# MLP down projection with plain weight sums: no negations, other orders of the products and of the last norm

## The diff under test

The signs of the sums on the hidden side are set so that every weight sum is a plain sum. ScalarE's negations (`negate`) go. Adding transfers go from ten to eight in a half; loads of the block `b_one` are fewer, and two steps (6 and 7) are loaded as plain blocks. The products follow in another order, and for each half `sum_two` and `sum_one` come one behind the other ahead of VectorE's work on step 3; `add_part` moves ahead of the step's split. Parts of the result with the opposite sign are added with a negated scale. The last norm takes its row halves in another order. Three smaller edits lie elsewhere: a split of the `g_pg` weights is moved by one gate row and by one `embed`, the first `b_sum` loads are issued earlier, and five small matmuls on the identity are put ahead of a wait in the expert stage.

```diff
-        part_bank = [(near[0:2], far[0:2], near[0:2], near[2:4], near[0:2], near[2:4], near[0:2])
+        part_bank = [(near[0:2], far[0:2], near[2:4], near[2:4], near[0:2], near[0:2], near[0:2])
                      for near, far in ((gb, mb), (mb, gb))]
-        part_first = (True, True, False, True, False, False, False)
-        part_quarter = ((0, 0), (0, 0), (0, 1), (1, 1), (1, 1), (0, 1), (1, 0))
-        bank_before = (None, None, 0, None, 2, 3, 4)
+        part_first = (True, True, True, False, False, False, False)
+        part_quarter = ((0, 0), (0, 0), (1, 1), (0, 1), (0, 1), (1, 1), (1, 0))
+        bank_before = (None, None, None, 2, 0, 4, 5)
         S2, S1, S4 = 1, 2, 3
+        P_A11, P_A12, P_S1, P_S4, P_S2, P_S3, P_A22 = range(PARTS)
...
-        part_operand = (a11, a12, s_two[:, :, :], a11, a21, a12, a22)
+        part_operand = (a11, a12, a11, a12, s_two[:, :, :], a21, a22)
...
-            load_units(g_pgla, A["w_proj_gla_2"][0], 0)
...
+            load_unit(g_pgla, 0, A["w_proj_gla_2"][0], 0)
+            sp.wait_ge(summed, 2)
+            load_sums(0)
+            load_unit(g_pgla, 1, A["w_proj_gla_2"][0], 512)
...
-            sp.wait_ge(n_sd, rows_count(5, NT - 1))
-            load_sums(0)
...
             for h in range(HALVES):
                 for kc in range(2):
-                    pool.wait_ge(b_negated, NEGATED * h + kc + 1)
-                    add_block(h, kc, 1, b_sum[kc], weight_block(h, 1, 1, kc))
-                    add_block(h, kc, 2, b_sum[kc], weight_block(h, 0, 0, kc))
+                    pool.wait_ge(b_sum_in[kc], loaded(h, "sum", 1))
+                    add_block(h, kc, ADD_T1, b_sum[kc], weight_block(h, 0, 0, kc))
                 for kc in range(2):
-                    pool.wait_ge(b_negated, NEGATED * h + 3 + kc)
-                    add_block(h, kc, 3, (b_one[1], b_far)[kc], weight_block(h, 1, 1, kc))
+                    pool.wait_ge(b_one_in[kc], loaded(h, "one", 1))
+                    add_block(h, kc, ADD_T3, (b_one, b_far)[kc], weight_block(h, 1, 1, kc))
                 for kc in range(2):
-                    pool.wait_ge(b_negated, NEGATED * h + 5 + kc)
-                    add_block(h, kc, 4, w_stage[kc], weight_block(h, 1, 1, kc))
+                    pool.wait_ge(w_lo_done, step(h, 4 + kc))
+                    add_block(h, kc, ADD_T2, b_sum[kc], weight_block(h, 1, 1, kc))
                 for kc in range(2):
-                    pool.wait_ge(b_negated, NEGATED * h + 7 + kc)
-                    add_block(h, kc, 5, b_sum[kc], weight_block(h, 1, 0, kc))
+                    pool.wait_ge(w_lo_done, step(h, 8 + kc))
+                    add_block(h, kc, ADD_T4, b_sum[kc], weight_block(h, 1, 0, kc))
...
             act.wait_ge(pg_scale, 1)
-            for j in range(4):
+            for j in range(3):
                 gate_rows(0, j, 4 + j + 1)
             split_hi(g_pg.chunk0 + 3, 1)
+            gate_rows(0, 3, 8)
...
-            def negate(dst, src):
-
-                act.activation(dst[:, :, :], src[:, :, :], ACT.Copy, scale=-1.0).then_inc(b_negated, 1)
...
                 for n in range(PARTS - 2):
                     step_split_hi(h, 2 * n + 3)
                     part_split_hi(h, n + 2)
-                    if n == 0:
-                        act.wait_ge(w_lo_done, step(h, 2))
-                        act.wait_ge(b_added[0], loaded(h, "added", 2))
-                        negate(w_stage[0], b_sum[0])
                     step_split_hi(h, 2 * n + 4)
...
-                    elif n in (1, 2):
-                        act.wait_ge(w_lo_done, step(h, n + 3))
-                        negate(b_sum[n - 1], b_sum[n - 1])
...
             act.wait_ge(part_low, V_PARTS + PARTS * HALVES)
+            early_squares((0, 1))
             last_root_of(0)
+            step_split_hi(HALVES - 1, 13)
             last_root_of(1)
+            early_squares((2, 3))
...
             for j in range(NT):
+                if j == NT - 1:
+                    split_lo(g_pg.chunk0 + 3, 1)
                 embed(0, j)
                 final_gain(0, j)
-            split_lo(g_pg.chunk0 + 3, 1)
...
-                dve.scalar_tensor_tensor(xt, part_bank[h][n][j][:, :], mlp_scale[:, t:t + 1], xt, ALU.mult, ALU.add)\
+                scale = mlp_scale_less if u else mlp_scale
+                dve.scalar_tensor_tensor(xt, part_bank[h][n][j][:, :], scale[:, t:t + 1], xt, ALU.mult, ALU.add)\
                     .then_inc(out_dve, 1)
...
-                dve.tensor_tensor(s_two[:, :, :], a22, a21, ALU.subtract).then_inc(hid_summed, 1)
+                dve.scalar_tensor_tensor(s_two[:, :, :], a21, -1.0, a22, ALU.mult, ALU.subtract).then_inc(hid_summed, 1)
...
-                dve.tensor_tensor(a11, s_two[:, :, :], a11, ALU.add).then_inc(hid_summed, 1)
+                dve.scalar_tensor_tensor(a11, s_two[:, :, :], -1.0, a11, ALU.mult, ALU.subtract).then_inc(hid_summed, 1)
...
-                dve.tensor_tensor(a12, a12, s_two[:, :, :], ALU.subtract).then_inc(hid_summed, 1)
+                dve.scalar_tensor_tensor(a12, a12, -1.0, s_two[:, :, :], ALU.mult, ALU.subtract).then_inc(hid_summed, 1)
...
                 step_split_lo(h, 2)
                 sum_two(h)
+                sum_one(h)
                 for n in range(PARTS - 2):
+                    for j in range(2):
+                        add_part(h, n, j)
                     step_split_lo(h, 2 * n + 3)
                     part_split_lo(h, n + 2)
-                    add_part(h, n, 0)
+                    if n == 0:
+                        sum_four(h)
                     step_split_lo(h, 2 * n + 4)
-                    add_part(h, n, 1)
-                    if n == 0:
-                        sum_one(h)
-                    elif n == 1:
-                        sum_four(h)
...
+                    if first and r is None:
+                        for _ in range(5):
+                            pe.matmul(gb[2][:, 0:P], ident[:, :], ident[:, :], start=True, stop=True,
+                                      skip_group_check=True)
                     if first:
                         pe.wait_ge(valued, 1 if r is None else r * NT + 1)
```

More of the change, by code:

```diff
@@ L211, in two_blocks @@
         half_ms, root_bias = row_sums[:, 0, :], row_sums[:, 1, :]
-        mlp_scale = row_sums[:, 4, :]
+        mlp_scale, mlp_scale_less = row_sums[:, 4, :], row_sums[:, 5, :]
         r_place = small("r_place", [P, 2 * NT])
@@ L221, in two_blocks @@
         F = 53
-        xn_at = {1: 41, 2: F + 36, 6: F + 40}
+        xn_at = {1: 41, 2: F + 36, 5: F + 0, 6: F + 40}
         xn_at = {n: at(f"xn_{n}", page, [P, NT, D]) for n, page in xn_at.items()}
-        xn_at.update({n: xn_at[2] for n in (3, 4, 5)})
+        xn_at.update({n: xn_at[2] for n in (3, 4)})
         gain = at("gain", F + 48, [P, D])
@@ L387, in two_blocks @@
         part_lo = [at(f"part_lo{s}", F + 20 + 8 * s, [P, 8, 256], F32R) for s in range(2)]
-        b_one = [at(f"b_one{s}", F + 36 - 4 * s, [P, 4, 512]) for s in range(2)]
+        b_one = at("b_one", F + 32, [P, 4, 512])
         s_two = at("s_two", F + 36, [P, 8, 256])
@@ L425, in two_blocks @@
         squared = [at(f"squared{s}", F + 51 + s, [P, 512]) for s in range(3)]
-        mlp_squared = [at(f"mlp_squared{s}", F + 44 + 2 * s, [P, D]) for s in range(2)]
+        mlp_squared = [at(f"mlp_squared{s}", F + 36 + 2 * s, [P, D]) for s in range(2)]
         last_squared = at("last_squared", F + 0, [P, 2, NT, 512])
@@ L557, in taken @@
             return out_act if g.taker == "act" else out_dve
-        part_bank = [(near[0:2], far[0:2], near[0:2], near[2:4], near[0:2], near[2:4], near[0:2])
+        part_bank = [(near[0:2], far[0:2], near[2:4], near[2:4], near[0:2], near[0:2], near[0:2])
                      for near, far in ((gb, mb), (mb, gb))]
-        part_first = (True, True, False, True, False, False, False)
-        part_quarter = ((0, 0), (0, 0), (0, 1), (1, 1), (1, 1), (0, 1), (1, 0))
-        bank_before = (None, None, 0, None, 2, 3, 4)
+        part_first = (True, True, True, False, False, False, False)
+        part_quarter = ((0, 0), (0, 0), (1, 1), (0, 1), (0, 1), (1, 1), (1, 0))
+        bank_before = (None, None, None, 2, 0, 4, 5)
         S2, S1, S4 = 1, 2, 3
-        SUM_LOADS, STAGE_LOADS, ONE_LOADS, ADDS, NEGATED = 1, 2, 2, 5, 8
+        P_A11, P_A12, P_S1, P_S4, P_S2, P_S3, P_A22 = range(PARTS)
+        SUM_LOADS, ONE_LOADS, ADDS = 1, 1, 4
+        ADD_T1, ADD_T3, ADD_T2, ADD_T4 = 1, 2, 3, 4
         step_stage = (w_stage[0], w_stage[1], w_stage[0], w_stage[1], b_sum[0], b_sum[1], w_stage[0], w_stage[1],
-                      b_one[1], b_far, b_one[0], b_one[1], b_sum[0], b_sum[1])
+                      b_sum[0], b_sum[1], b_one, b_far, b_sum[0], b_sum[1])
         V_T3, V_K1, V_K2, V_S1, V_T2, V_S2, V_T1, V_S3, V_S4, V_T4 = range(1, 11)
@@ L588, in two_blocks @@
         v_stage = (w_stage[0], w_stage[1], v_sum, w_stage[0], v_b12, v_b22, v_sum)
```

(95 more changed lines are left out.)

## The program it belongs to

```python
def second_block(x, norm_mix, w_in, ..., w_out, norm_mlp, w_ff1, w_ff2, norm_final):
...
        x = x + mix @ w_out[layer]

        h2 = rms_norm(x, norm_mlp[layer])
        x = x + jnp.square(jax.nn.relu(h2 @ w_ff1[layer])) @ w_ff2[layer]
    return rms_norm(x, norm_final)


def reference(x, p, ...):
    x = first_block(x, p, ...)
    return second_block(x, ...)
```

## Where the time went without the edit

| | |
|---|---|
| time, median of 3 runs | 1661.4 us (1660.77 to 1662.41) |
| the profiled execution | 1659.68 us, span 1658.1 us |
| TensorE matmul (PE) busy | 1642.8 us, 99% of the span |
| TensorE weight load (PEld) busy | 1240.3 us, 75% |
| VectorE (DVE) busy | 1043.9 us, 63% |
| ScalarE (ACT) busy | 717.3 us, 43% |
| GpSimd (POOL) busy | 120.2 us, 7% |
| DMA, mean over the span | 216 GB/s |
| mean granted TensorE clock | 0.999 of full speed |
| chain of work that ended last | PE 93%, DVE 3%, DMA 2%, ACT 1%, issue 1% |

### Profiler output for the unedited kernel

How to read it: one execution, slowest core, us unless ns; L and a number is a source line. 1 busy time by engine, 2 the same in 40 slices (tenths; PEclk the granted TensorE clock), 3 DMA queues, 4 the chain that set the end, 5 groups by cost and what they waited for, 6 DMA issues and landing times.

```text
span 1658.1 us, 25321 instructions
## 1 busy us (share of the span) xinstructions
PE 1642.8 (99%) x10318; PEld 1240.3 (75%) x10318; DVE 1043.9 (63%) x1372; ACT 717.3 (43%) x908; POOL 120.2 (7%) x173
## 2 busy tenths in 40 slices
PE   9999999999999999999999999999999999999998
PEld 7899998864545535553688877788888889889986
DVE  6989767553243334324678746567675577878887
ACT  6576552421101101111366533444642377757775
POOL 4000100000000000000111022210010001000000
PEclk9999999999999999999999999999999999999999
DMA  8232224878999999999551232124353249667864
GB/s 279 65 114 78 103 78 182 348 312 327 428 430 428 427 429 430 428 427 429 223 178 43 89 102 77 52 79 134 108 191 102 90 153 252 153 183 224 204 145 122
DMA packets 93697, 358.28 MB, mean 216 GB/s; under 512 B 8016, under 2 KB 8032, under 8 KB 81312
## 3 DMA queue, kind: packets, MB, share of 16 engines
q1 hardware_dynamic: 81264, 330.67, 51.7%
q0 software_dynamic: 12336, 26.23, 8.0%
HBM read 349.54 MB, written 7.34 MB: 215 GB/s over the span
## 4 chain that ended last, share of the span: by engine, by line
PE 93%; DVE 3%; DMA 2%; ACT 1%; issue 1%; POOL 0%; DVEq 0%; ACTq 0%; POOLq 0%
PE bank L3446 32%; PE bank L3874 13%; PE bank L4314 9%; PE bank L3609 9%; PE bank L3887 6%; PE bank L4289 6%; PE bank L3781 4%; PE bank L3820 3%; PE bank L4046 2%; PE bank L3471 2%; PE bank L3492 1%; DMA ring<-in_w 1%; DMA stage<-in_w_ff 1%; PE bank L4076 1%; PE bank L4099 1%
## 5 line engine op out<-in xcount | busy, mean ns | idle before, releaser
L3874 PE MATMUL bank<-ring,xgT 128*64 128x512 f32 x992 | 216.1, 592 | 0.7 <-ACT xgT L1627 0.6
L3446 PE MATMUL bank<-act_hi,w_hi 128*128 128x512 f32 x544 | 215.3, 396 | 0.0
L3446 PE MATMUL bank<-act_hi,w_lo 128*128 128x512 f32 x544 | 212.0, 390 | 0.0
L3446 PE MATMUL bank<-act_lo,w_hi 128*128 128x512 f32 x544 | 211.8, 389 | 0.0
L3874 PEld LDWEIGHTS bank<-ring,xgT 128*64 128x64 f32 x992 | 71.9, 137 | 141.0 <-issue 139.8
L1326 ACT ACTIVATE w_hi<-w_stage 128x2048 fp32r<-128x2048 f32 x50 | 96.0, 1920 | 139.4 <-PE bank L3446 130.5
L2237 DVE TENSOR_TENSOR w_lo<-w_stage,w_hi 128x2048 fp32r<-128x2048 f32 x50 | 115.1, 2303 | 61.8 <-ACT w_hi L1326 60.1
L4314 PE MATMUL bank<-down,part_hi 128*128 128x512 f32 x448 | 138.4, 390 | 0.2 <-issue 0.2
L3446 PEld LDWEIGHTS bank<-act_hi,w_hi 128*128 128x128 f32 x544 | 102.1, 188 | 23.3 <-issue 2.8
L3446 PEld LDWEIGHTS bank<-act_hi,w_lo 128*128 128x128 f32 x544 | 102.1, 188 | 21.6
L1657 ACT ACTIVATE y_hi_sb<-bank,slot_tables 128x512 fp32r<-128x512 f32 x32 | 22.0, 687 | 222.0 <-PE bank L3887 220.7
(11 more groups left out here) (598 smaller groups left out, 3781.0 us busy)
## 6 DMA issues: line engine op xcount, KB each, us to landing
ring<-in_w SPq DMA_DIRECT2D x93, 2048.0 KB, 16.3
w_stage<-in_w_in SPq DMA_DIRECT2D x39, 1024.0 KB, 5.2
w_stage<-in_w_ff SPq DMA_DIRECT2D x19, 1024.0 KB, 6.7
b_sum<-in_w_ff POOLq DMA_DIRECT2D x12, 1024.0 KB, 11.6
w_stage<-in_w_out SPq DMA_DIRECT2D x8, 1024.0 KB, 5.1
b_one<-in_w_ff SPq DMA_DIRECT2D x6, 1024.0 KB, 7.4
stage<-in_w_ff SPq DMA_DIRECT2D x5, 1024.0 KB, 6.6
x_tm<-in_x SPq DMA_DIRECT2D x8, 512.0 KB, 9.6
```

The lines of the kernel that those rows point to most:

```text
L3446: ins = pe.matmul(banks[j][:, :], left, right, start=(kc == 0 and k == 0 and n_pass == 0), stop=(kc == g.chunks - 1 and k == g.ktiles - 1 ...
L3874: ins = pe.matmul(dst[mine, :], xgT[:, 4 * kh + k, slots], up_weights(2 * w + kh, q, k, ahead), start=(kh == 0 and k == 0), stop=(kh == 1 ...
```

## Forecast, written ahead of the run

TensorE was taken to bound the stage, with VectorE's low parts late at each half's start: 7.5 us lost less 2.7 given back, about +4.8 us, gave 1666.0 us, between 1661.5 and 1669.0 eight times in ten.

## Timing with the edit

Run time stayed within half a per cent, up by 0.37%.

| | before | after |
|---|---|---|
| median of 6 runs | 1661.44 us | 1668.35 us (1666.63 to 1669.67) |
| ratio, 95% interval | | 1.0037 [1.0026, 1.0047] |
| the profiled execution, its span | 1659.68, 1658.1 us | 1668.63, 1666.9 us |
| PE busy | 1642.8 us, 99% | 1648.3 us, 99% |
| DVE busy | 1043.9 us, 63% | 1044.3 us, 63% |

A forecast was written before the change was run, and what follows sets the result against it.

The forecast's parts named there:

- Negations and fewer transfers are worth nothing by themselves: Down products: ScalarE's sixteen negations and the dropped adding transfers free engines that were not late, so gain nothing by themselves.
- Step 3 at 1437.2, step 4 near 1443.9, 3.9 us lost in the first half: Start of half 0: VectorE's low parts end then; TensorE stands 2.7 us for step 3, 3.9 us lost in all.
- 3.6 us lost in the second half: Second half's down products: about 3.6 us lost, there without the two small operations on the scale.
- the second wait: Second half's down products: TensorE's wait for step 4's low part, counted at 1.2 us.
- 2.7 us given back: Two old TensorE waits that may go, 1.7 us in the block products and 1.0 us for w_lo.
- The wait of 1.0 us for `w_lo`: TensorE's old wait for w_lo: its 1.0 us given back, if it is the split that moves.
- The wait of 1.7 us in the block products of the first half: Block products: this wait of 1.7 us may go when the loads meet fewer adding transfers.
- The order of banks and the tail cost nothing: The tail behind the last product stays as it is; the sum holds no term for the banks.
- The five small matmuls fill an existing wait: Five small matmuls put ahead of a wait: they fill an existing wait, with no term in the sum.

## Afterwards

### Why the prediction was right, and where its terms were off

The prediction held that TensorE bounds this stage, that relieving ScalarE and the adding transfers is worth nothing by itself, and that the time would rise because VectorE's low part of step 3, and then of step 4, comes late at the start of each half. It gave 1666.0 us (1661.5 to 1669.0); measured were 1668.35 us, 0.37% above the kernel before. The mechanism was right; the two halves lost more than forecast (8.4 us for 7.5), and less was given back (about 1.5 for 2.7).

The cause of the loss is VectorE's order at the start of each half. A product takes two steps of weights, and VectorE writes the low part of each. Ahead of that of step 3, which had 0.9 us to spare, VectorE now does sum_one, a sum on the hidden side (2.3 us), and both additions to `x` (1.4 us together), and ahead of that of step 4 also sum_four, another (2.3 us); of all these only one addition stood ahead of step 4 before. It works without a gap, step 3 ends at 1437.3 and step 4 at 1443.9, and TensorE starts on them 0.06 and 0.15 us later. The two halves of the down products together take 8.4 us longer, 1.7 of them through a fall of TensorE's clock behind one of the waits. With VectorE's order alone changed, so that sum_two fills an idle gap, the additions stand behind step 3 and sum_four behind step 4, 7.8 of these 8.4 us are gone and the time is 1660.41 us (0.9993 of the kernel before, interval 0.9983 to 1.0002). Conversely, one more operation of 2.3 us at this place in the kernel before costs 3.1 us (1665.35 us).

Point by point:

- *Negations and fewer transfers are worth nothing by themselves*: right in the main. ScalarE's busy time fell by 29 us, and by the medians only about 1.5 us were gained outside the down products, with some 1.6 us of uncertainty; the waits below account for it.
- *Step 3 at 1437.2, step 4 near 1443.9, 3.9 us lost in the first half*: measured 1437.3 and 1443.9. The half grew by 4.2 us; of the 0.3 us more, 0.15 are the time from the end of step 4's low part to TensorE's start on it, and 0.1 lie in the ten steps behind it (54.81 us against 54.68 in the kernel before with that one operation more).
- *3.6 us lost in the second half*: measured 4.2. That it came so near is luck, for it left out the clock: behind a wait of 2.3 us the granted clock fell to 0.50 and TensorE lost 1.7 us, while the second wait, which the forecast had counted at 1.2 us, did not occur, since a slower TensorE needed step 4 later. So 1.7 us too little stand against 1.2 too much.
- *2.7 us given back*: the largest miss. The wait of 1.0 us for `w_lo` went. The wait of 1.7 us in the block products of the first half shrank to 0.6 instead of going: the load of weights that it hangs on took 12.28 us in place of 13.39, and in all kernels with the change 12.1 to 12.5, so beside fewer adding transfers it is only about a tenth shorter. That the fewer transfers are the reason, and what slows the rest, was not tried. The block products of the second half, of which the forecast said nothing, became 0.4 us longer (81.1 for 80.6), and 0.5 to 2.0 us longer in the three changed kernels with another order of VectorE; the loads that they hang on there took 10.5 to 12.0 us.
- *The order of banks and the tail cost nothing*: right. With VectorE's order mended a half of the down products ran as one piece of 76.95 us in the new order of banks, and from the last matmul to the end of the span the change takes 6.1 us against 6.2.
- *The five small matmuls fill an existing wait*: right, and they gain nothing. The wait of 0.9 us is gone, but from the matmuls ahead of it to those behind it the expert stage takes 13.9 us with them and 13.8 without.

That only the place of sum_one ahead of step 3 is at fault, which the wording of the forecast may suggest, is wrong: with sum_one and the additions moved behind step 3, and the rest in its order, step 3 was in time, step 4 came no earlier (26.5 us after the start of the half's products, in place of 25.8), and the kernel took 1674.02 us. What counts is the amount of work up to step 4, not the one operation that stands first.

How often the clock falls in the runs of the change isn't known, for the trace is of one execution. The mean granted clock was 0.998 in five of its six runs, as in that one, and 0.999 in the sixth; but the kernel before has 0.998 to 1.000 in its runs too, so this doesn't settle it.

### What to carry to other kernels

Where one engine runs without a gap and a helper feeds it in steps, add up the helper's work between two of its deadlines before moving anything into that stretch: its share of the whole span (63% here) says nothing about it. Relief for an engine that was not late (29 us less for ScalarE here) buys next to nothing; it must be paid for with no operation on the engine that is. And when a late operand is found, move work out of the stretch, into an idle gap or behind the last deadline, instead of changing places inside it.

### What the runs showed of the hardware

TensorE's clock made one wait dearer than two. A single wait of about 4.4 us ahead of product 2 let the granted clock fall from 1.00 to 0.50 (2.4 to 1.2 GHz) in both halves of the kernel with sum_one moved, and the ten steps behind it took 57.3 and 56.3 us in place of 54.7, so that the halves grew by 7.4 and 6.3 us, where two waits of 2.29 and 0.96 us in the change cost 4.2 us; behind waits of 1.0 us and less in the down products it stayed at 1.00. Of two waits of 2.29 us each in the changed kernel, after like work, one was followed by a fall and the other was not. The Trainium skill, on the page "TensorE: Matmul & The Clock Gate" (What's actually happening), knows these two levels only and says that the point of change varies from run to run, because the monitor's window runs freely beside the kernel; the trace agrees, with two equal waits that ended differently, though the reason can't be seen in it.

Turning a subtraction of two tensors into a form with a factor of -1 cost VectorE nothing: 2.28 to 2.29 us for 128x2048 float32 in either form. The Trainium skill warns on the page "Vector Engine (DVE) Microarchitecture Reference" (Points that are easy to get wrong) that this form with two sources in SBUF that are not bf16 halves the throughput; against the plain subtraction these rows show no such loss.
